# The 16-bit copy of the gate and output weights is written one pass later, and four weight conversions are issued later

### What does this kernel compute?

```python
qa, ka, va, hq, hf, hi, hg, ga, gb = split_columns(x @ w_in_l)
o_attn, attn_state = attn_fn(qa, ka, va)                 # window of 128, grouped queries, sinks
q, k, v, log_f = hgrn_gates(hq, hf, hi, lb)
o_hg, hg_state = hgrn_fn(q, k, v, log_f)                 # gated linear recurrence, 128x128 state a head
o_hg = rms_norm(o_hg, norm_g_l) * silu(hg)
merged = sigmoid(ga) * o_attn + sigmoid(gb) * o_hg
x = layer_norm(ALPHA * x + merged @ w_out_l)
u, val = split(x @ w_up_l)                               # conv over u, width 3
x = layer_norm(ALPHA * x + (gelu(conv(u)) * val) @ w_down_l)
```

### What was edited?

The eight units of gates and output projection (`U_HG` to `U_O + 1`) are added to `UNSTORED`. In the second pass they are cast as before but not stored; in the third pass they are loaded from float32 `W` again, cast, and stored for the fourth and fifth. Of the five units converted by DMA alone, four are issued at later steps of the second pass: at `U_HI + 1`, `U_GA`, `U_HG` and `U_HG + 1` instead of `U_Q`, `U_F + 2`, `U_F + 3` and `U_Q + 1`; the fifth stays at `U_O`.

```diff
 CONVERTED = list(range(U_UP, U_UP + 10, 2))
-CONVERT = {(1, ("unit", at)): [(u, half) for half in range(2)] for at, u in zip((U_Q, U_F + 2, U_F + 3, U_Q + 1, U_O), CONVERTED)}
-UNSTORED = {(1, U_DN + 1), (1, U_DN + 3), (1, U_DN + 5)}
+CONVERT = {(1, ("unit", at)): [(u, half) for half in range(2)] for at, u in zip((U_HI + 1, U_GA, U_HG, U_HG + 1, U_O), CONVERTED)}
+UNSTORED = {(1, u) for u in (*range(U_HG, U_UP), U_DN + 1, U_DN + 3, U_DN + 5)}
 CAST = {(0, u) for u in range(U_HG)} | {(1, u) for u in range(U_HG, NU_W) if u not in CONVERTED} | {(st + 1, u) for st, u in UNSTORED}
 STORED = CAST - UNSTORED
```

### What did one profiled run look like?

One profiled execution on the slowest core, in us unless ns is written; L12 is line 12 of the kernel. 1 busy time (PEld: TensorE's weight loads), 2 busy tenths in 40 slices (PEclk: granted clock), 3 DMA queues, 4 the chain that ended last, 5 costly groups with the idle time before them and its releaser, 6 DMA issues.

```text
span 1425.7 us, 26980 instructions; the slowest of 8 cores (1414.6 to 1425.7 us)
## 1 busy us (share of the span) xinstructions
PE 1260.2 (88%) x8436; PEld 629.2 (44%) x8436; DVE 949.3 (67%) x1913; ACT 730.3 (51%) x1286; POOL 218.1 (15%) x277
## 2 busy tenths in 40 slices
PE   3878879988999998789998999979999987976996
PEld 1544434444444444344443444434554443433442
DVE  1545664786566677586996676766887576785645
ACT  2565667634555457436654467426564446524520
POOL 1220230102001220213432210001001120000002
PEclk9899999999999999999999999999999999988998
DMA  9999999896789972655987862533333466332442
GB/s 149 217 219 219 197 177 199 206 230 175 182 204 216 199 226 100 205 178 178 262 253 217 212 173 92 205 114 116 123 119 130 148 129 196 125 121 103 148 153 114
DMA packets 63242, 247.01 MB, mean 173 GB/s; under 512 B 5232, under 2 KB 25968, under 8 KB 40384
## 3 DMA queue, kind: packets, MB, share of 16 engines
q1 hardware_dynamic: 51184, 197.73, 41.6%
q0 software_dynamic: 11920, 47.55, 22.9%
HBM read 241.01 MB, written 60.97 MB: 212 GB/s over the span
## 4 chain that ended last, share of the span: by engine, by line
PE 59%; DVE 13%; DMA 11%; issue 8%; ACT 4%; POOL 3%; DVEq 1%; SPq 0%; ACTq 0%; POOLq 0%
PE pb L658 28%; PE pb L665 16%; PE pb L989 9%; DMA ss_wbuf<-W 5%; DMA sb_wbuf<-Wb 3%; DVE sb_stat L1250 2%; DMA sb_wbuf<-W 2%; DVE sb_S L1393 1%; DMA Wb<-ss_wbuf 1%; POOL sb_rs L1566 1%; PE pb L675 1%; DVE sp_x L1440 1%; POOL sb_rs L1564 1%; PE pb L702 1%; DVE sp_rg L1438 1%
## 5 line engine op out<-in xcount | busy, mean ns | idle before, releaser
L658 PE MATMUL pb<-sp_ke,sb_wbuf 128*128 128x512 bf16 x1408 | 318.8, 380 | 5.9 <-DVE sp_kb L1421 1.5
L658 PEld LDWEIGHTS pb<-sp_ke,sb_wbuf 128*128 128x128 bf16 x1408 | 133.6, 98 | 156.7 <-issue 10.6
L665 PE MATMUL pb<-sb_wbuf,sp_xTb 128*128 128x512 bf16 (+1 forms) x576 | 136.3, 385 | 9.8 <-DVE sp_bufA L1450 6.5
L665 PE MATMUL pb<-sb_wbuf,sb_xTb 128*128 128x512 bf16 (+1 forms) x576 | 129.6, 374 | 0.9 <-ACT sb_v_st L1080 0.6
L1216 ACT ACTIVATE sp_rg<-pb 128x512 f32<-128x512 f32 x88 | 52.6, 598 | 124.7 <-PE pb L658 123.6
L1100 ACT ACTIVATE sb_tg<-pb 128x512 f32<-128x512 f32 x108 | 64.3, 595 | 99.9 <-PE pb L665 96.0
L989 PE MATMUL pb<-sb_wbuf,sb_xe 128*128 128x512 bf16 x448 | 99.0, 379 | 3.8 <-DMA sb_wbuf<-W 2.2
L1355 DVE TENSOR_TENSOR sb_xe<-sb_xe,sb_masks 128x512 bf16<-128x512 bf16 x136 | 55.1, 425 | 67.1 <-ACT sb_xe L1131 64.5
L665 PE MATMUL pb<-sb_wbuf,sp_kb 128*128 128x512 bf16 x352 | 87.9, 397 | 12.2 <-DVE sp_x L1450 6.1
L658 PE MATMUL pb<-sb_xTb,sb_wbuf 128*128 128x512 bf16 x384 | 92.7, 393 | 3.3 <-ACT sp_bufA L1143 1.9
L1564 POOL TENSOR_SCALAR sb_rs<-sb_mv 128x1 f32<-128x1 f32 x35 | 21.6, 617 | 416.0 <-DVE sb_mv L1252 415.9
(11 more groups left out here) (278 smaller groups left out, 2245.7 us busy)
## 6 DMA issues: line engine op xcount, KB each, us to landing
sb_wbuf<-Wb SPq DMA_DIRECT2D x110, 1024.0 KB, 6.1
sb_wbuf<-W POOLq DMA_DIRECT2D x29, 1024.0 KB, 12.1
Wb<-sb_wbuf SPq DMA_DIRECT2D x27, 1024.0 KB, 11.1
sb_xe<-xtok SPq DMA_DIRECT2D x34, 256.0 KB, 5.7
y<-sp_x SPq DMA_DIRECT2D x16, 512.0 KB, 3.1
Wb<-W POOLq DMA_DIRECT2D x10, 512.0 KB, 14.2
sp_bufA<-s SPq DMA_DIRECT2D x10, 512.0 KB, 5.7
hs<-sp_bufA SPq DMA_DIRECT2D x10, 512.0 KB, 5.3
```

Source lines behind the costliest of these rows:

```text
L658: ins = pe.matmul(pb[b][:, 0:n], lhsT=w[:, k, c4 * 128:(c4 + 1) * 128], rhs=rhs(k), start=(k == 0), stop=(k == 7))
L665: ins = pe.matmul(pb[b][0:m, a:512], lhsT=lhs(k), rhs=w[:, k, a:512], start=(k == 0), stop=(k == 7))
```

### How long did it take before?

| | |
|---|---|
| measured, median of 3 | 1425.07 us (1423.7 to 1427.44) |
| the profiled execution | 1426.7 us |
| its span, slowest core | 1425.7 us |
| spans of the 8 cores | 1414.6 to 1425.7 us |
| TensorE busy | 1260.2 us (88%) |
| VectorE busy | 949.3 us (67%) |
| ScalarE busy | 730.3 us (51%) |
| GpSimd busy | 218.1 us (15%) |
| hardware DMA queue (SyncE) | 197.73 MB, 41.6% of 16 engines |
| software DMA queue (GpSimd) | 47.55 MB, 22.9% of 16 engines |

### What happened to the run time?

New time over old: 1.0117, so slower.

| | before | changed |
|---|---|---|
| median, all runs of the comparison | 1426.26 us | 1446.61 us (1441.48 to 1447.39, 4 runs) |
| ratio, with 95% interval | | 1.0117 [1.0068, 1.0167] |
| spans of the 8 cores, profiled execution | 1414.6 to 1425.7 us | 1425.8 to 1445.2 us |
| mean of those 8 spans | 1420.2 us | 1437.1 us |

The change makes the kernel slower by 1.2%, some 17 us by the ratio, and 16.9 us by the mean of the cores; the two medians lie 20.4 us apart. Ratios leave out executions in which the cores of one die ran over 1% longer at a lower granted clock than the other die's, while medians are over all executions.

A forecast was written before the change was run, and what follows sets the result against it. The prediction took TensorE to bound the kernel where the change acts, with transfers beside it. Its terms, -1 for the front, +3 for the state's transfer, +1 for late buffers, made +3, of which 2 reach the end: 1427 us, range 1417 to 1437.

The forecast's parts named there:

- no clear change: Whole kernel: within 0.3% of the time before, given a chance of 0.42; slower 0.33, faster 0.25.
- TensorE bounds the kernel, and in the second pass's gates no weight is waited for: Second pass's gates: TensorE limits, transfers run beside it; longest wait 2.6 us on VectorE, its only DMA wait 0.2 us.
- Emptying the front is worth 1 us: Second pass's front: what is freed is off the path; loads coming a little earlier gain 1 us.
- The four conversions go to the place that the stores leave: Second pass: four conversions move from the full front to where the stores were; no term in the sum.
- The stores were sized by their landing time: Eight stores, 11.1 us each from issue to landing, leave the second pass and add 89 us to the third.
- The sample state's transfer in the third pass gets 3 us longer: Third pass, start of the sample state's work: the 8.22 us transfer grows by 3 us, some on the path.
- all other late buffers: Third pass: other buffers arriving late beside casting loads and stores cost about 1 us.
- The rest of the third pass's loads hides: Third pass: most of 48 us more of loads and 89 us of stores hides behind TensorE's work.
- The way to the other side: Second pass's front: emptying it returns most of 8.5 idle us, third pass has room: 1417 us; faster by over 0.3%: 0.25.

### Why was the prediction wrong?

The forecast was no clear change, 1427 us with 1437 as the upper end; measured were 1446.61 us, ratio 1.0117. The main cause: the four conversions, DMAs that turn a float32 unit into bf16 within HBM, moved into the second pass's gates, fill the 16 DMA engines there, so that the next pass's key and value unit lands late (19.6 us instead of 8.2 on core 0) and TensorE waits for it. The stretch from the end of the second pass's front to its merge, which holds the gates, took 126.1 us instead of 111.5 (mean of eight cores), +14.6 beside the 16.9 us by which the mean core got longer in all. With the four conversions alone put back to the front the stretch took 110.4 us and the whole kernel was at 1.0051 of before (the mean core got 9.5 of its 16.9 us back); with only the conversions moved, and the stores left where they were, it took 144.3 us and the kernel was at 1.0204. The second cause is in the third pass: 6.4 us up to the sample state.

Point by point:

- **TensorE bounds the kernel, and in the second pass's gates no weight is waited for: right.** On the slowest core before, the longest wait for VectorE in those gates was 2.6 us and the only one for DMA 0.2 us. But the DMA engines were at a share of 0.91 to 0.96 there on all eight cores, and no limit on what could be added was drawn from the gates' share.
- **Emptying the front is worth 1 us, as TensorE's gaps there end with ScalarE and VectorE: right in kind.** Its DMA share went from 0.95 to 0.27, and the mean core reached the front's end 3.3 us earlier; with only the conversions moved, the front was as empty and its end came 1.0 us earlier. TensorE's longest wait in the front, 5.4 us for VectorE, stayed the same.
- **The four conversions go to the place that the stores leave, at no cost: this is the step that failed.** It took the places as equal and gave the conversions no term in the sum. In DMA engine time they are not equal. From 205 to 305 us the engines were busy 93.5 us before and 74.2 us with the stores gone (shares of 0.94 and 0.74, mean of eight cores), so the seven stores of that window take about 2.8 us each, 19 us together. A conversion takes about 9 us: the front's window from 150 to 200 us lost 35.3 us of DMA time as the four conversions left, and got 8.8 back with one. Four are 36 us. So 17 us more go into a stretch that had about 6 free, 11 too many; the two cores that kept a high clock lost 10.1 and 13.0 us there. As an estimate from these figures the account comes near in all three kernels with conversions in the gates: 74 + 36 = 110 us of transfers against the 110.5 us from 205 us to the merge in the changed kernel; 74 + 27 = 101 against 101.4 with three conversions; 74 + 19 + 36 = 129 against 131 with stores and conversions both.
- **The stores were sized by their landing time, 11.1 us each, 89 us together.** The prediction said itself that this time holds queueing and overlaps with other transfers; 2.8 us of the engines is what one costs others. Landing times sized neither what the gates gained nor what they could take.
- **The sample state's transfer in the third pass gets 3 us longer, some of it on the path: right mechanism, too small.** The transfer went from 8.22 to 14.41 us on the slowest core, and the stretch from the second pass's last down matmul to the state's first matmul from 86.7 to 93.1 us: 6.4 us, where 3 had been set for the transfer and 1 for all other late buffers. With only the four units that the third pass uses first stored later, and the conversions in the front, the stretch took 86.4 us and the kernel's time did not differ from before (0.9988 [0.9962, 1.0014]); so the 6.4 us come with the other four, whose casting loads and stores are in flight at that moment.
- **The rest of the third pass's loads hides: right.** From the state on to the end the mean core lost 1.4 us.
- **The way to the other side, 1417 us by freeing the front**, did not come: at most 3.3 us came back, and the gates took 14.6.

The lower clock on six cores in the changed kernel's gates (0.81) is not the main cause, but it has a share. The two cores that had 0.99 and 0.97 from 215 to 305 us lengthened as well, from 111.9 to 122.0 us and from 110.7 to 123.7 us. On the other six the slower matmuls fill part of the time that would have been waited (their wait for the late unit is 2.6 to 6.4 us against 11.3), and the stretch took 125.1 to 129.3 us; from the two to the six is about 4 us. Another execution of the changed kernel (1447.39 us), of which only each core's span and mean clock are known, says the same more plainly: six cores had a mean clock of 0.962 to 0.968 and took 1431.6 us on average, some 11 us more than the 1420.2 us before; the two at 0.943 and 0.944 took 1437.8 and 1446.3 us, about 10 us more again, and one of them set the time. In the one execution whose slowest core was not at 0.943 to 0.945 but at 0.960, the kernel took 1441.48 us. So the lower clock adds some 5 us to the measured time by this comparison; no run changes the clock alone.

### What carries over to other kernels?

Work that is moved from one full stretch to another is to be priced in busy time of the 16 DMA engines, read from the change of the DMA share with and without it, and not in landing times: here a conversion within HBM cost about 9 us, a store of a bf16 unit 2.8 us, though by the medians of the kernel before half a conversion landed in 14.2 us and a store in 11.1 us. That nothing waits for DMA in a stretch does not mean that it has room; at a share of 0.94 it had 6 us in 100. Before bulk transfers are deferred, look at what small transfer on the chain they will be in flight with: four units cast and stored ahead of the sample state's transfer cost nothing, and eight that reached into it cost 6.4 us.

### What did the runs show of the hardware?

- A DMA that converts float32 to bf16 within HBM costs the DMA engines about three times what the store of a bf16 unit from SBUF costs: about 9 us against 2.8 us for 1 MB written, by the change of the DMA share with all eight cores at work. With four of them in place of the stores, the GB/s that the profile shows fall from 219 to 157 in the gates while the share rises from 0.93 to 1.00 (core 1). The Trainium skill ("DMA: Bandwidth & Descriptors", section "Bandwidth") measures 6.15 us for a 1 MB transfer from HBM to SBUF on a core whose neighbour is idle. The trace is near it: the 1 MB loads of the bf16 copy took 6.1 us from issue to landing by the median before and 5.9 us in the changed kernel. The 9 us are for 1 MB written from 2 MB read.
- Six of eight cores ran the changed kernel's gates at a granted clock of 0.79 to 0.81, neither full speed nor half of it, for about 150 us, with TensorE busy 43.4 of 45 us on core 7. A group of eight matmuls of this shape took 2.27 us there, one group after the other, and 1.90 us before (core 7, timeline, changed and then before):

```profile
219.81 2.27 PE L665 MATMUL pb<-sb_wbuf,sb_xTb 128*128 128x512 bf16 x8
```

```profile
221.66 1.90 PE L665 MATMUL pb<-sb_wbuf,sb_xTb 128*128 128x512 bf16 x8
```

Ahead of it TensorE had been idle for 5.4 us at the end of the front, but so it had in the kernel before, on the same core, without such a stretch. The kernels that differ from this one by one part showed 0.97 or more on all cores from 200 to 260 us. Nor was TensorE much less busy in the kernel before, 42.62 of the same 45 us at a clock of 1.00. What set it stays open.
